# Down products of the experts in plain fp32, and expert output rows in two halves of 512 columns

### Which function is being tuned?

```python
def swiglu(x, w_gate, w_up, w_down):
    return (jax.nn.silu(x @ w_gate) * (x @ w_up)) @ w_down
# 64 routed experts (width 256), each token goes to 8 of them; one shared expert
#   xs = the token rows of an expert, rw = their routing weights
#   yb = swiglu(xs, w_gate[e], w_up[e], w_down[e]) * rw[:, None]
routed = segment_sum(yb, row_token)
shared = swiglu(t, w_sh_gate, w_sh_up, w_sh_down)
out = layer_norm(DEEPNORM_ALPHA * x + routed + shared)
```

### What does the change do?

Down weights are no longer split. They are loaded straight into one fp32 tensor `down` with two halves (one for each of two experts in turn), and `project` does four plain fp32 matmuls of 128 x 512 instead of twelve in fp32r. The cast of the down weights on ACT, their subtraction on POOL, and the low part of the hidden rows on DVE are gone.

The output rows are in two halves of 512 columns. Each has its own buffer `y_rows`, its own index `scatter_now`, its own semaphore `y_added` and its own table `y_s` in HBM. POOL issues two accumulating scatters of 2 KB rows for a block; the first waits for ACT's half only, the second for DVE's. The stores of the shared expert and the reads in `combine` are two DMAs where there was one.

SP now loads the down weights of the next expert when the last down products of the previous expert are done (these lie in the first block of the present one), and issues the gate and up loads after that. PE waits at the start of an expert for the down weights of the expert before.

```diff
             def load_d(u, w):
-                sp.dma_start(raw_d[u][:].rearrange("p (k f) -> p k f", f=D),
+                sp.dma_start(down[:, u * WD:(u + 1) * WD].rearrange("p (k f) -> p k f", f=D),
                              w.rearrange("(k p) f -> p k f", p=P)).then_inc(d_in[u], 16)
+            sp.sem_inc(d_in[1], 16)
...
-            def next_d(e, u):
-
-                held(sp, d_split, e + 1, g.passed)
-                load_d(u, of(g.w_down, e + 1))
+            def next_d(e, u, first):
+
+                held(sp, downed, first * 2 + 2 * SH, g.passed)
+                load_d(1 - u, of(g.w_down, e))
...
             def store(n):
-                sp.wait_ge(y_act, n + 1)
-                sp.wait_ge(y_dve, n + 1)
-                sp.dma_start(g.y[ds(n * P, P), :], y[:]).then_inc(y_out, 16)
+                for half, kept in ((0, y_act), (1, y_dve)):
+                    sp.wait_ge(kept, n + 1)
+                    sp.dma_start(g.y[half][ds(n * P, P), :], y[half][:]).then_inc(y_out, 16)
...
+            def pair(i, gu_left):
+                for u in (1, 0):
+                    _, (first,) = nc.values_load_multi_w_load_instructions(
+                        g.bounds[0:1, ds(i * 2 + (1 - u), 1)], (sp.engine,), min_val=0, max_val=MOST)
+                    if gu_left or u:
+                        next_d(i * 2 + (2 - u), u, first)
+                    if gu_left - 1 + u > 0:
+                        next_gu(i * 2 + (2 - u), u)
...
             def scatter(s):
 
-                held(pool, y_act, s + SH, g.passed)
-                held(pool, y_dve, s + SH, g.passed)
-                held(pool, to_ready, s + 1, g.passed)
-                pool.indirect_dma_start(out=g.y, out_offset=bass.IndirectOffsetOnAxis(ap=to[:], axis=0), in_=y[:],
-                                        in_offset=None, compute_op=ALU.add).then_inc(y_added, 16)
-
-            def split_down(e, u):
-                held(pool, d_cast, e + 1, g.passed)
-                nc.gpsimd.tensor_tensor(down[:, part(u, LOW)], raw_d[u][:], down[:, part(u, HIGH)], ALU.subtract
-                                        ).then_inc(d_split, 1)
+                for half, kept in ((0, y_act), (1, y_dve)):
+                    held(pool, kept, s + SH, g.passed)
+                    held(pool, to_ready, s * 2 + (half + 1), g.passed)
+                    pool.indirect_dma_start(out=g.y[half],
+                                            out_offset=bass.IndirectOffsetOnAxis(ap=to[half][:], axis=0),
+                                            in_=y[half][:], in_offset=None, compute_op=ALU.add
+                                            ).then_inc(y_added[half], 16)
...
             def project(n, at):
 
-                held(pe, h_low_kept, n + 1, g.passed)
+                held(pe, h_kept, n + 1, g.passed)
...
                 for half in range(2):
                     for k in range(F // P):
-                        nc.tensor.matmul(y_ps[half][:], h_high[:, k, :], down[:, w(HIGH, half, k)], start=(k == 0),
-                                         stop=False)
-                        nc.tensor.matmul(y_ps[half][:], h_high[:, k, :], down[:, w(LOW, half, k)], start=False,
-                                         stop=False)
-                        mm = nc.tensor.matmul(y_ps[half][:], h_low[:, k, :], down[:, w(HIGH, half, k)], start=False,
+                        mm = nc.tensor.matmul(y_ps[half][:], hT[:, k, :], down[:, w(half, k)], start=(k == 0),
                                               stop=(k == F // P - 1))
                     mm.then_inc(downed, 1)
...
             def begin(e, u, i, first, last):
                 held(pe, gu_split, e * PIECES + PIECES, g.passed)
+
+                if isinstance(e, int) and e == 0:
+                    pe.wait_ge(d_in[0], 16)
+                else:
+                    held(pe, d_in[1 - u], (i + (1 if u else 2)) * 16, g.passed)
...
                 if not isinstance(e, int) or e:
-                    act.wait_ge(gated, first + SH)
-                    held(act, downed, first * 2 + 2 * (SH - 1), g.passed)
-                act.wait_ge(d_in[u], (i + (1 if u or (isinstance(e, int) and e == 0) else 2)) * 16)
-                nc.scalar.copy(down[:, part(u, HIGH)], raw_d[u][:]).then_inc(d_cast, 1)
+                    held(act, gated, first + SH, g.passed)
...
-                    dve.wait_ge(y_out, 16 * (SH - 1))
-                    held(dve, y_added, m * 16, g.passed)
-                    nc.vector.tensor_copy(to[:], index[:, ds(n, 1), 0]).then_inc(to_ready, 1)
-                    nc.vector.tensor_scalar(y[:, 512:D], y_ps[1][:], index[:].bitcast(F32)[:, ds(n, 1), 1], None,
+                    dve.wait_ge(y_out, 32 * (SH - 1))
+                    for half in range(2):
+                        held(dve, y_added[half], m * 16, g.passed)
+                        nc.vector.tensor_copy(to[half][:], index[:, ds(n, 1), 0]).then_inc(to_ready, 1)
+                    nc.vector.tensor_scalar(y[1][:], y_ps[1][:], index[:].bitcast(F32)[:, ds(n, 1), 1], None,
                                             ALU.mult).then_inc(y_dve, 1)
...
-                dve.wait_ge(h_high_kept, n + 1)
-                nc.vector.tensor_tensor(h_low[:], h_ps[:, 0:F].rearrange("p (k t) -> p k t", k=F // P), h_high[:],
-                                        ALU.subtract).then_inc(h_low_kept, 1)
```

More of the change, by code:

```diff
@@ L1421, in experts @@
         index = sb("gather_index", [P, NBLK + 1, 2], U32)
-        now, to = sb("gather_now", [P, 1], U32), sb("scatter_now", [P, 1], U32)
+        now = sb("gather_now", [P, 1], U32)
+        to = [sb(f"scatter_now{half}", [P, 1], U32) for half in range(2)]
         GU, WD = 2 * 2 * D, 2 * D
         raw_gu = [sb(f"gu_raw{u}", [P, GU]) for u in range(2)]
-        raw_d = [sb(f"down_raw{u}", [P, WD]) for u in range(2)]
+        down = sb("down_w", [P, 2 * WD])
         gu_high = [sb(f"gu_high{u}", [P, GU], F32R) for u in range(2)]
         gu_low = [sb(f"gu_low{u}", [P, GU], F32R) for u in range(2)]
-        down = sb("down_parts", [P, 2 * 2 * WD], F32R)
-        HIGH, LOW = 0, WD
-        part = lambda u, which: slice(u * 2 * WD + which, u * 2 * WD + which + WD)
         xg = sb("x_rows", [P, D])
         x_high, x_low = sb("x_highT", [P, KT, P], F32R), sb("x_lowT", [P, KT, P], F32R)
-        h_high, h_low = sb("h_highT", [P, F // P, P], F32R), sb("h_lowT", [P, F // P, P], F32R)
-        sg, hid, y = sb("silu_gate", [P, F]), sb("hidden", [P, F]), sb("y_rows", [P, D])
+        hT = sb("hiddenT", [P, F // P, P])
+        sg, hid = sb("silu_gate", [P, F]), sb("hidden", [P, F])
+        y = [sb(f"y_rows{half}", [P, 512]) for half in range(2)]
         bank = lambda n: ctx.enter_context(nc.psum_tensor(n, [P, 512], F32))
@@ L1518, in _ @@
                 store(n)
-            with sp.Fori(0, E // 2 - 2) as i:
-                for u in (1, 0):
-                    next_gu(i * 2 + (2 - u), u)
-                    next_d(i * 2 + (2 - u), u)
-            next_gu(E - 3, 1)
-            next_d(E - 3, 1)
-            next_d(E - 2, 0)
+            def pair(i, gu_left):
[6 more added lines that the diff above has]
+                        next_gu(i * 2 + (2 - u), u)
+            with sp.Fori(0, E // 2 - 2) as i:
+                pair(i, 2)
+            pair(E // 2 - 2, 1)
+            pair(E // 2 - 1, 0)
         @block.gpsimd
@@ L1583, in _ @@
             held(pool, x_arr, last * 16 + (16 * SH + 32), g.passed)
-            held(pool, y_added, last * 16 + 16, g.passed)
+            for half in range(2):
+                held(pool, y_added[half], last * 16 + 16, g.passed)
         @block.tensor
@@ L1625, in body @@
                 if m is not None:
-                    held(pe, d_split, own + e, g.passed)
+                    held(pe, d_in[u], own * 16 + (i * 16 + 16), g.passed)
                     project(n - 1, own if u else 1 - own)
                 elif not isinstance(n, int) or n:
-                    pe.wait_ge(d_split, 1)
                     project(n - 1, 0)
@@ L1659, in keep_y @@
                 if m is None:
-                    wait(act, y_out, n * 16)
-                    nc.scalar.copy(y[:, 0:512], y_ps[0][:]).then_inc(y_act, 1)
-                else:
-                    act.wait_ge(y_out, 16 * (SH - 1))
-                    held(act, y_added, m * 16, g.passed)
-                    nc.scalar.activation(y[:, 0:512], y_ps[0][:], ACT.Copy,
+                    wait(act, y_out, n * 32)
+                    nc.scalar.copy(y[0][:], y_ps[0][:]).then_inc(y_act, 1)
+                else:
+                    act.wait_ge(y_out, 32 * (SH - 1))
+                    held(act, y_added[0], m * 16, g.passed)
+                    nc.scalar.activation(y[0][:], y_ps[0][:], ACT.Copy,
                                          scale=index[:].bitcast(F32)[:, ds(n, 1), 1]).then_inc(y_act, 1)
@@ L1726, in begin, with body @@
                     split_gu(e + 1, 1 - u)
-            def body(n, m, own, e, u):
+            def body(n, m, own, i, u):
```

(5 more changed lines are left out.)

44 lines of the change are left out of this document (20 added, 24 removed).

### What did one profiled run look like?

One profiled execution on the slowest core, in us unless ns is written; L12 is line 12 of the kernel. 1 busy time (PEld: TensorE's weight loads), 2 busy tenths in 40 slices (PEclk: granted clock), 3 DMA queues, 4 the chain that ended last, 5 costly groups with the idle time before them and its releaser, 6 DMA issues. The chain is left out here.

```text
span 4903.0 us, 69970 instructions
## 1 busy us (share of the span) xinstructions
PE 4040.6 (82%) x21435; PEld 2775.1 (57%) x21437; DVE 2481.5 (51%) x4223; ACT 1683.8 (34%) x3273; POOL 1164.0 (24%) x881
## 2 busy tenths in 40 slices
PE   6999989999888888688846788788888889898770
PEld 3444445555556666444425666676666677677650
DVE  1604965545555555355562265545545544544638
ACT  1001115445444444343312144334333333433420
POOL 0000000000033333200006644333333333333430
PEclk8999988768999999888868889899898999999985
DMA  3001320110099999821114277766766766766746
GB/s 96 17 26 64 107 91 1 35 36 9 12 363 393 390 406 372 337 69 60 59 38 162 83 215 222 219 179 167 210 166 189 209 167 150 208 153 170 232 106 209
DMA packets 324895, 784.15 MB, mean 160 GB/s; under 512 B 27560, under 2 KB 207144, under 8 KB 289382
## 3 DMA queue, kind: packets, MB, share of 16 engines
q0 software_dynamic: 95088, 470.92, 30.9%
q1 hardware_dynamic: 229630, 310.93, 19.0%
HBM read 642.81 MB, written 139.32 MB: 160 GB/s over the span
## 5 line engine op out<-in xcount | busy, mean ns | idle before, releaser
L1620 PE MATMUL gate_up_ps<-gu_high,x_highT 128*128 128x512 f32 x1416 | 617.7, 436 | 80.1 <-DVE x_lowT L1703 66.3
L1709 DVE TENSOR_TENSOR gu_low<-gu_raw,gu_high 128x1024 fp32r<-128x1024 f32 x260 | 541.6, 2140 | 211.7 <-ACT gu_high L1655 211.7
L200 PE MATMUL p_bank<-xT,wcol 128*128 128x512 f32 (+1 forms) x1600 | 593.3, 531 | 5.1 <-DMA wcol<-in_w_in_dram 3.3
L1621 PE MATMUL gate_up_ps<-gu_low,x_highT 128*128 128x512 f32 x1416 | 594.3, 420 | 0.0
L1622 PE MATMUL gate_up_ps<-gu_high,x_lowT 128*128 128x512 f32 x1416 | 591.5, 418 | 0.0
L200 PEld LDWEIGHTS p_bank<-xT,wcol 128*128 128x128 f32 x1600 | 278.6, 191 | 302.3 <-issue 300.8
L1730 DVE TENSOR_TENSOR hidden<-silu_gate,gate_up_ps 128x256 f32<-128x256 f32 x177 | 73.6, 416 | 628.2 <-ACT silu_gate L1680 628.2
L1535 POOL DMA_INDIRECT x_rows<-x_s,gather_now x179 | 174.8, 977 | 909.6 <-DVE gather_now L1697 877.4
L1620 PEld LDWEIGHTS gate_up_ps<-gu_high,x_highT 128*128 128x128 f32 x1416 | 294.4, 208 | 162.4 <-DVE x_lowT L1703 85.3
L559 PE MATMUL scores<-k_head,q_head 64*128 64x512 f32 (+3 forms) x640 | 349.5, 682 | 24.4 <-DMA v_head<-out_dram 20.8
L1543 POOL DMA_INDIRECT y_s<-y_rows,scatter_now x161 | 255.9, 1589 | 359.4 <-DVE y_rows L1721 300.7
(11 more groups left out here) (258 smaller groups left out, 6492.0 us busy)
## 6 DMA issues: line engine op xcount, KB each, us to landing
gu_raw<-in_w_gate_dram SPq DMA_DIRECT2D x64, 1024.0 KB, 5.7
gu_raw<-in_w_up_dram SPq DMA_DIRECT2D x64, 1024.0 KB, 12.0
down_raw<-in_w_down_dram SPq DMA_DIRECT2D x64, 1024.0 KB, 13.7
wcol<-in_w_in_dram SPq DMA_DIRECT2D x20, 512.0 KB, 4.0
x_s<-x SPq DMA_DIRECT2D x17, 512.0 KB, 2.6
xin<-in_x_prompt_dram SPq DMA_DIRECT2D x16, 512.0 KB, 3.6
out_dram<-rows POOLq DMA_DIRECT2D x8, 1024.0 KB, 8.3
x_res<-in_x_prompt_dram SPq DMA_DIRECT2D x16, 512.0 KB, 4.4
```

The source lines that it names most:

```text
L200: mm = nc.tensor.matmul(bank[c][:, 0:n], wcol[u][:, k, :], xT[:, k, s:s + n], start=(k == 0), stop=(k == KT - 1))
L1620: nc.tensor.matmul(out, x_high[:, k, :], both(gu_high, k), start=(k == 0), stop=False)
L1621: nc.tensor.matmul(out, x_high[:, k, :], both(gu_low, k), start=False, stop=False)
L1709: nc.vector.tensor_tensor(gu_low[u][:, at], raw_gu[u][:, at], gu_high[u][:, at], ALU.subtract).then_inc(gu_split, 1)
```

### How long did it take before?

| | |
|---|---|
| median of 3 runs | 4908.13 us (4898.7 to 4909.73) |
| profiled execution | 4904.67 us |
| its span (first to last instruction) | 4903.0 us |
| mean granted TensorE clock | 0.88 |

### Faster or slower?

The kernel now needs 6.0% less time.

The changed kernel takes 4612.32 us (median of 4 runs, 4591.13 to 4614.3) against 4903.41 of the kernel before (4 runs, 4892.98 to 4909.73): a ratio of 0.940, interval 0.937 to 0.943. The forecast was 4630. The profiled execution has 4614.3 us and a span of 4612.4, 290.6 less than before.

The account below looks back on a forecast made before the run. PE bounds the kernel except at expert starts, where it waits for DVE, held by POOL's subtraction. Terms +34.5 - 221 - 53 - 35 - 5 + 1.2 = -278 us from 4904.67 give 4626, median 4630; range 4575 to 4745.

Parts of the forecast that it names:

- What bounds the kernel: Routed experts: PE is the bound except at expert starts, where DVE's first piece stands still until POOL's subtraction ends.
- Down products: Every block: four fp32 products become eight instructions, 3.42 us for 2.73, so PE gets 0.69 us longer a block.
- A: 50 blocks with no weight split in them or just before: 9.32 us each becomes 10.01, +34.5 us.
- rival 4: Down products: the clock falls to half level in the fp32 work, +544 us, 5174 us; chance 0.03.
- Start of an expert, C: 46 blocks with a split, none before: without cast and POOL's subtraction, 15.05 us becomes 10.25, -221 us.
- The block after, B: 46 blocks without a split, following one: gather issued ahead of weight loads, 11.76 us becomes 10.6, -53 us.
- Rival 1: Blocks after a split and one-block experts: DMA engines become the bound, gather wait stays, 4735 us; chance 0.18.
- Experts of one block, D: 17 blocks, split after split: 13.44 us becomes 11.4, middle of bounds 10.01 and 12.7, -35 us.
- Scatters: POOL's two half-row scatters a block: at most 3.2 us, hidden, so worth nothing; bounds 0 and +0.3 us a block.
- Rival 2: Weight splits: POOL's scatter issues hold DVE as its subtraction did, +145 us, 4775 us; chance 0.07.
- Rest of the sum: Outside the routed stretch: shared expert's blocks -5.0 us; stores, zeros, `combine` reads and last down products +1.2 us.

### Why was the prediction right, point by point?

**What bounds the kernel.** Right. The starts of the experts held the time, and POOL's subtraction upon DVE's split was most of it. Removed (with the down load earlier by it) it gives 80% of the gain, put back alone it takes nearly all of it. The coincidence of ends in the earlier trace rows had said so.

**Down products.** Exact: A went from 9.32 to 10.01, +34.7 us for 34.5, and the clock stayed at its full level in all of A (0.99 in the stretch), so rival 4 didn't come about.

**Start of an expert, C.** 10.24 for 10.25, with details that cancel. In the timeline above the casts start 1.64 us into the block (booked 1.79), but DVE's first piece 3.48 us in, not 2.9: DVE had waited 1.30 us for a scatter to land, was busy with the right half of the output rows until 3612.82, and began 0.77 us after that. `hidden` had 1.4 us of slack, not 2.

**The block after, B.** 10.40 for 10.6. The order of gather and loads counts, as the runs with the other order and with the idle cast show. What was mis-sized is how seldom the gather is late: the transposes start 5.83 us into B in the mean, where 5.56 is no wait at all and 6.9 was the figure for a gather that still takes 8 us. Rival 1 had the price of a late gather right but not its frequency: the six B blocks in which PE waited over 0.5 us for it took 12.4 us in the mean, for 12.45. But the order isn't all. Turned round it gives 11.05, so it is 0.65 of the 2.05 us that B won against 11.76 + 0.69. In the kernel before, gathers landed 7.4 us into B in the mean and the gate products, mostly at the half-level clock, ended at 7.4 as well, so that PE's waits in the list are short and either alone would have held the block. With C's long waits both went: gathers now land at 4.5 us, and the clock is at its full level in 43 of 46 windows. The run without POOL's subtraction comes nearest to parting them: gathers still land at 7.0 us there, the clock is below full in 8 windows, and B is 11.17 us. So the late gather was most of it, and to book nothing for the clock in B did little harm.

**Experts of one block, D.** 11.40 for 11.4, but this is luck of a mean. I took the middle of 10.01 and 12.7; in truth the median of the 17 is 10.04, while three take 14.5, 14.8 and 16.5. These long ones lie in rows of such experts, where ACT waits for the up weights. The window of one, then the load that it waits for and ACT's wait:

```profile
2831.42:2846.22 14.80, 10.47 (x46) 6.96 (x44) 8.04 (x14) 6.75 (x11) 4.22 (x4) 0.94 1.08 343
```

```profile
2822.24 1.49 SPq L1486 DMA_DIRECT2D gu_raw<-in_w_up_dram  x1
...
2837.86 3.89 ACT L1656 CAST gu_high<-gu_raw 128x1024 fp32r<-128x1024 f32 x4 [5.78 <-DMA gu_raw<-in_w_up_dram]
```

The DMA engines are full (share 1.08), and the load, issued in the block before, landed only at 2837.83, 15.6 us after its issue. My upper bound for D, 12.7 us, was too low for single blocks.

**Scatters.** This is the term that failed, though the sum doesn't show it. I booked nothing, with bounds of 0 and +0.3 us a block. Beside whole rows the halves gain 25 us in the changed kernel, and alone in the old one they cost 51. I had costed them as instructions of POOL in a block with room, and had named ACT's earlier release without a price; what counts is who stands behind them in POOL's queue (the subtraction) and which engine their earlier landing frees (ACT). The sum was not hurt, since C and B were booked as if no landing were late, which is nearly so with the halves and is not without them.

**Rival 2** was right to be held unlikely: with a scatter beside them DVE's pieces keep to 1228 ns at most. Its other direction is real, and who comes first decides it. In the changed kernel 48 of the 316 scatters of the stretch were issued while one of DVE's four pieces ran: each of them ended 1.43 to 1.45 us after the end of that piece, so that the issue took up to 2.59 us. The 33 that had begun before the piece kept to 1.56 to 1.59 us. The Trainium skill, page "SBUF — State Buffer", in the box of its section "SBUF: two separate sides", says that POOL can't write descriptors while a DVE operation in a two-port mode holds the shared pair; the section "Who interferes with whom" infers that a `tensor_tensor` doesn't stall them. DVE's pieces are of that kind, and for these scatters the trace goes against the inference; the box's own case isn't run here.

**Rest of the sum.** The shared expert: first gate product to block 17 is 217.4 us before and 213.2 after, -4.2 for -5.0. Behind block 176: -1.3 for +1.2. The stretch -284.4 for -274.4, of which B has 9.

**Do the parts add up?** Going back from the changed kernel to the one without POOL's subtraction: +139 (cast), +15 to +25 (loads' order), +25 (rows), -110 (products: 159 x 0.69) = 4681 to 4691; that kernel has 4674. Near enough, in that neighbourhood. From the old kernel's side they don't add: the halves change sign.

What stays open: in the two versions with a subtraction more on DVE, 17 of the 97 scatters that were issued while a piece ran ended 1.4 us after the fourth piece and not after the running one, which makes their issue up to 5.33 us long. Why these waited on wasn't tested.

### What carries over to other kernels?

When an instruction takes several times its median, look for the one on another engine whose end it shares, and test it by putting that one instruction back on idle data: here a single POOL subtraction in each expert was worth more than all the matmul time that the change added. Before you cost a moved or added DMA at nothing, list what stands behind it in its queue and which side of the neighbouring transfers it falls on; 1 us in the order of a gather and a weight load decided between 10.40 and 11.05 us in the mean block after a split. And when a wait goes, look at TensorE's clock in the block behind it as well: a part of the gain can lie there. A part that helps in the new kernel may hurt in the old one, so an ablation is read only for the kernel in which it was made.

### What did the runs show of the hardware?

- A DVE subtraction of two SBUF tensors of 1024 columns, 1.22 us alone, stands still until a POOL subtraction ends that began before it, and ended 1.08 to 1.09 us after that in all 62 cases of one run; it needn't be the first piece.
- The reverse holds for POOL's indirect scatter if DVE's subtraction was first: the issue, 1.58 us alone, ended 1.4 us after the end of the running piece in all 48 cases of the changed kernel (up to 2.59 us, in two other versions up to 5.33), and DVE's pieces stayed at 1.215 to 1.228 us. A scatter issued before the piece lost nothing.
- Behind blocks with a split in which PE waited up to 5.1 us for DVE, its clock was below the full level in 41 of 46 blocks; in the changed kernel, where such waits are left in three places, in 3 of 46.
- A scatter of 128 rows costs POOL 1.58 us for rows of 2 KB and 1.59 for rows of 4 KB: halving the rows halves nothing there.
- A gather issued 1.0 us behind a weight load made PE wait until 7.9 us after its issue; 0.8 us ahead of the loads it was in place within 6.1 us.
